# The third pair of an FFN's first chunk in the seven-product form, with a wait per token sum

### What is the reference?

```python
D_MODEL, D_FF = 1024, 2816

def swiglu(h, w_in, w_out):
    gate, up = jnp.split(h @ w_in, 2, axis=-1)
    return (jax.nn.silu(gate) * up) @ w_out

def macaron_half(x, g_pre, g_post, w_in, w_out):
    return x + FFN_RES_SCALE * rms_norm(swiglu(rms_norm(x, g_pre), w_in, w_out), g_post)
```

### Which lines change?

`SUMMED_FROM` goes from (3, 1) to (2, 1): in the first chunk the third pair is also in the seven-product form. The number of such pairs in that chunk becomes odd (nine), so the load counters are worked out by `raw_of`, and the loops get one tile behind them. The one wait of TensorE for all four token remainders ahead of the first such pair becomes four waits, one ahead of each product that needs one. In the tile that prepares the first such pair (both chunks), ScalarE and VectorE work in another order: the gate's split goes ahead of that of the first two weight sums; ScalarE makes the up half's high part before the hidden tile's and the last weight sum's high part after it; VectorE makes the last weight sum after the product with silu. VectorE makes the token remainders in that tile, in the order first, second, third, fourth.

```diff
--- before.py
+++ after.py
@@ -608,7 +608,7 @@
                 src = lambda half: w_in[:, :, c * FF_K * P + half * D_FF:c * FF_K * P + half * D_FF + P]
             return lambda sp: sp_pair(sp, n, src)
 
-        SUMMED_FROM = (3, 1)
+        SUMMED_FROM = (2, 1)
         SUMMED = sum(FF_K - first_j for first_j in SUMMED_FROM)
         A_BANK, B_BANK, E_BANK = 0, 2, 7
         FFN_NORM = (0, 2, 3, 5)
@@ -619,6 +619,11 @@
         def summed_base(f, c):
 
             return f * SUMMED + (FF_K - SUMMED_FROM[0]) * c
+
+        def raw_of(f, c, m):
+
+            slot, in_chunks = m % 2, [(FF_K - first_j + 1 - m % 2) // 2 for first_j in SUMMED_FROM]
+            return slot, 16 * (f * sum(in_chunks) + sum(in_chunks[:c]) + m // 2 + 1)
 
         def token_half(buf, k, a):
 
@@ -704,7 +709,11 @@
                         (first_pair_of(f"ffn{f}", c + 1) if c + 1 < FF_CHUNKS else load_next)(sp)
                     sp_row(sp, i, r0, h0, w_out[(c * FF_K + k) * P:(c * FF_K + k + 1) * P, n * 512:(n + 1) * 512])
 
-        def pe_summed(pe, n, q):
+        def pe_summed(pe, n, q, f=None):
+
+            def token_sum(i):
+                if f is not None:
+                    pe.wait_ge(s_tlo, 4 * f + i)
 
             def product(bank, weights, tokens, fresh):
                 for k in range(KD // 2):
@@ -728,17 +737,21 @@
             product(A_BANK, of_pair(0, 0), half(0, 0), True).then_inc(s_prod, 1)
             pe.wait_ge(s_sum_lo, q * 2 + 1)
             after_first(pe, s_joined, q, 3, 2)
+            token_sum(1)
             product(E_BANK, of_sum((s12_hi, s12_lo), 0), of_sum(first), True).then_inc(s_prod, 1)
             pe.wait_ge(s_moved, q * 4 + 1)
+            token_sum(2)
             product(B_BANK, of_sum((s12_hi, s12_lo), 1), of_sum(second), False).then_inc(s_prod, 1)
             product(A_BANK, of_pair(0, 1), half(1, 0), False).then_inc(s_pair_mm[0], 1)
             pe.wait_ge(s_pair_lo[1], n + 2)
             pe.wait_ge(s_moved, q * 4 + 3)
+            token_sum(3)
             product(B_BANK, of_pair(1, 0), of_sum(third), False).then_inc(s_prod, 1)
             pe.wait_ge(s_sum_lo, q * 2 + 2)
             pe.wait_ge(s_moved, q * 4 + 2)
             product(E_BANK, of_sum((s4_hi, s4_lo)), half(1, 1), False).then_inc(s_prod, 1)
             pe.wait_ge(s_joined, q * 3 + 1)
+            token_sum(4)
             product(B_BANK, of_pair(1, 1), of_sum(fourth), False).then_inc(s_pair_mm[1], 1)
 
         def pe_ffn(pe, f, m, m_next):
@@ -750,8 +763,7 @@
                 pe_first_pair(pe, n0, None if c else m)
                 for j in range(1, p):
                     pe_pair(pe, n0 + j)
-                pe.wait_ge(s_tlo, 4 * (f + 1))
-                pe_summed(pe, n0 + p, k0)
+                pe_summed(pe, n0 + p, k0, f if c == 0 else None)
                 with pe.Fori(0, FF_K - p - 1) as i:
                     pe_summed(pe, i + (n0 + p + 1), i + (k0 + 1))
 
@@ -805,9 +817,8 @@
                     summed = j + 1 == p
                     act.activation(warm[:, :], eps[:, 0:1], ACT.Silu)
                     if summed:
+                        act_hi0(act, 0, n0 + p, raw_of(f, c, 0)[1])
                         act_hi12(act, k0)
-                        act_hi0(act, 0, n0 + p, k0 // 2 * 16 + 16)
-                        act_hi4(act, k0)
                     else:
                         act_split_pair(act, 0, n0 + j + 1)
                     act.wait_ge(s_pair_mm[0], n0 + j + 2)
@@ -818,10 +829,12 @@
                         for dst, src in two_banks(flat_silu, 0, m):
                             ins = act.activation(dst, src, ACT.Silu)
                         ins.then_inc(s_pair_read[0], 1)
+                    if summed:
+                        act_hi2(act, 0, n0 + p, k0)
                     act.wait_ge(s_pair_read[1], n0 + j + 2)
                     act.activation(halves(hid_hi, j), hid[:, :, :], ACT.Copy).then_inc(s_hid_hi, 1)
                     if summed:
-                        act_hi2(act, 0, n0 + p, k0)
+                        act_hi4(act, k0)
                     else:
                         act_split_pair(act, 1, n0 + j + 1)
 
@@ -856,11 +869,16 @@
                     act_token_sums(act, f)
                 for j in range(1 - c, p):
                     tile(j)
-                summed_tile(p, n0 + p, k0, 1, False, k0 // 2 * 16 + 16)
+                slot, raw = raw_of(f, c, 1)
+                summed_tile(p, n0 + p, k0, slot, False, raw)
                 with act.Fori(0, (FF_K - p) // 2 - 1) as i:
                     for u in range(2):
-                        summed_tile(i * 2 + (p + 1 + u), i * 2 + (n0 + p + 1 + u), i * 2 + (k0 + 1 + u), u, False,
-                                    i * 16 + (k0 // 2 * 16 + 32))
+                        slot, raw = raw_of(f, c, 2 + u)
+                        summed_tile(i * 2 + (p + 1 + u), i * 2 + (n0 + p + 1 + u), i * 2 + (k0 + 1 + u), slot, False,
+                                    i * 16 + raw)
+                if (FF_K - p) % 2:
+                    slot, raw = raw_of(f, c, FF_K - p - 1)
+                    summed_tile(FF_K - 2, n0 + FF_K - 2, k0 + FF_K - p - 2, slot, False, raw)
                 for half in range(2):
                     act.sem_inc(s_pair_raw[half], 16 * (FF_K - p))
                 act_split_row(act, 0, r0, h0)
@@ -938,11 +956,12 @@
                 def tile(j, m=None):
                     summed = j + 1 == p
                     if summed:
-                        dve_sums(dve, 0, k0, k0 // 2 * 16 + 16)
+                        dve_sums(dve, 0, k0, raw_of(f, c, 0)[1])
+                        dve_lo_pair(dve, 0, 0, n0 + p)
                         dve_lo12(dve, k0)
-                        dve_lo_pair(dve, 0, 0, n0 + p)
-                        dve_sum4(dve, 0, k0)
-                        dve_lo4(dve, k0)
+                        if c == 0:
+                            dve_token_low(dve, f, 0)
+                            dve_token_low(dve, f, 2)
                     else:
                         dve_split_pair(dve, 0, n0 + j + 1)
                     dve.wait_ge(s_pair_mm[1], n0 + j + 2)
@@ -954,20 +973,20 @@
                         for (dst, src), (left, _) in zip(two_banks(flat_hid, 2, m), two_banks(flat_silu, 0, m)):
                             ins = dve.tensor_tensor(dst, left, src, ALU.mult)
                         ins.then_inc(s_pair_read[1], 1)
-                    beside_tokens = c == 0 and j == 1
-                    if beside_tokens:
-                        dve_token_low(dve, f, 1)
+                    if summed:
+                        dve_sum4(dve, 0, k0)
                     dve.wait_ge(s_hid_hi, hb + j + 1)
                     dve.tensor_tensor(halves(hid_lo, j), hid[:, :, :], halves(hid_hi, j).bitcast(F32),
                                       ALU.subtract).then_inc(s_hid_lo, 1)
-                    if beside_tokens:
-                        dve_token_low(dve, f, 2)
                     if summed:
                         dve_lo_pair(dve, 0, 1, n0 + p)
+                        if c == 0:
+                            dve_token_low(dve, f, 1)
+                        dve_lo4(dve, k0)
+                        if c == 0:
+                            dve_token_low(dve, f, 3)
                     else:
                         dve_split_pair(dve, 1, n0 + j + 1)
-                    if beside_tokens:
-                        dve_token_low(dve, f, 3)
 
                 def summed_tile(j, n, q, slot, last, raw=None):
 
@@ -1003,14 +1022,18 @@
                     dve_high_tokens(dve, f)
                     tile(0, FFN_NORM[f])
                     dve_token_sums(dve, f)
-                    dve_token_low(dve, f, 0)
                 for j in range(1 - c, p):
                     tile(j)
-                summed_tile(p, n0 + p, k0, 1, False, k0 // 2 * 16 + 16)
+                slot, raw = raw_of(f, c, 1)
+                summed_tile(p, n0 + p, k0, slot, False, raw)
                 with dve.Fori(0, (FF_K - p) // 2 - 1) as i:
                     for u in range(2):
-                        summed_tile(i * 2 + (p + 1 + u), i * 2 + (n0 + p + 1 + u), i * 2 + (k0 + 1 + u), u, False,
-                                    i * 16 + (k0 // 2 * 16 + 32))
+                        slot, raw = raw_of(f, c, 2 + u)
+                        summed_tile(i * 2 + (p + 1 + u), i * 2 + (n0 + p + 1 + u), i * 2 + (k0 + 1 + u), slot, False,
+                                    i * 16 + raw)
+                if (FF_K - p) % 2:
+                    slot, raw = raw_of(f, c, FF_K - p - 1)
+                    summed_tile(FF_K - 2, n0 + FF_K - 2, k0 + FF_K - p - 2, slot, False, raw)
                 dve_split_row(dve, 0, r0)
                 dve_split_row(dve, 1, r0)
                 summed_tile(FF_K - 1, n0 + FF_K - 1, k0 + FF_K - 1 - p, None, True)
```

### Where does the old version spend its time?

The page is one execution under the profiler, slowest core; times in us unless marked ns, Lnnn a source line. Parts: engine busy times, 40 slices in busy tenths (PEclk is TensorE's granted clock), DMA queues, the critical chain, the costliest instruction groups (busy, mean ns, idle before and its releaser), DMA issues. The chain is left out here.

```text
span 2552.5 us, 46136 instructions
## 1 busy us (share of the span) xinstructions
PE 2473.5 (97%) x18577; PEld 2255.0 (88%) x18577; DVE 1477.9 (58%) x2075; ACT 1070.2 (42%) x1876; POOL 110.1 (4%) x104
## 2 busy tenths in 40 slices
PE   8999999999879998999999999999999999999998
PEld 7998998999658886998899899899989779988997
DVE  7743764433636765874475587347562378744754
ACT  5531543222635653553254445225342444522542
POOL 0000001000102221000000100000010010000001
PEclk9999999999999999999999999999999999999999
DMA  4332324223470003332223422222323232322332
GB/s 132 83 95 62 84 80 133 66 74 89 142 235 20 3 14 116 91 91 71 79 83 99 149 86 80 87 79 82 116 81 106 66 104 84 91 73 76 83 110 104
DMA packets 285467, 229.44 MB, mean 90 GB/s; under 512 B 24924, under 2 KB 237046, under 8 KB 285320
## 3 DMA queue, kind: packets, MB, share of 16 engines
q1 hardware_dynamic: 285320, 227.38, 29.8%
HBM read 212.43 MB, written 14.91 MB: 89 GB/s over the span
## 5 line engine op out<-in xcount | busy, mean ns | idle before, releaser
L534 PE MATMUL ps<-row_hi,hid_hi 128*128 128x512 f32 x880 | 345.4, 392 | 0.0
L534 PE MATMUL ps<-row_hi,hid_lo 128*128 128x512 f32 x880 | 344.4, 391 | 0.0
L534 PE MATMUL ps<-row_lo,hid_hi 128*128 128x512 f32 x880 | 344.3, 391 | 0.0
L467 ACT ACTIVATE row_hi<-row_raw 128x512 fp32r<-128x512 f32 x200 | 124.2, 629 | 372.5 <-DMA row_raw<-in_ffn_w_out_dram 245.6
L475 DVE TENSOR_TENSOR row_lo<-row_raw,row_hi 128x512 fp32r<-128x512 f32 x200 | 141.5, 720 | 224.9 <-ACT row_hi L467 224.4
L534 PEld LDWEIGHTS ps<-row_lo,hid_hi 128*128 128x128 f32 x880 | 165.1, 188 | 36.8
L534 PEld LDWEIGHTS ps<-row_hi,hid_hi 128*128 128x128 f32 x880 | 165.2, 188 | 35.9
L534 PEld LDWEIGHTS ps<-row_hi,hid_lo 128*128 128x128 f32 x880 | 165.1, 188 | 35.8
L712 PE MATMUL ps<-act_hi,pair_hi 128*128 128x320 f32 x576 | 178.0, 309 | 3.6 <-ACT silu L816 3.6
L712 PE MATMUL ps<-t_lo,pair_hi 128*128 128x320 f32 x576 | 178.1, 309 | 0.0
L712 PE MATMUL ps<-act_lo,pair_hi 128*128 128x320 f32 x576 | 178.1, 309 | 0.0
(11 more groups left out here) (449 smaller groups left out, 5777.8 us busy)
## 6 DMA issues: line engine op xcount, KB each, us to landing
pair_raw<-in_ffn_w_in_dram SPq DMA_DIRECT2D x104, 512.0 KB, 5.0
row_raw<-in_ffn_w_out_dram SPq DMA_DIRECT2D x160, 256.0 KB, 3.0
ring_raw<-in_ffn_w_in_dram SPq DMA_DIRECT2D x72, 512.0 KB, 5.2
pair_raw<-in_even_w_in_dram SPq DMA_DIRECT2D x22, 512.0 KB, 3.8
x_memory<-x SPq DMA_DIRECT2D x15, 512.0 KB, 2.6
x<-x_memory SPq DMA_DIRECT2D x15, 512.0 KB, 4.4
norm_buf<-in_norm_g_dram SPq DMA_DIRECT2D x12, 512.0 KB, 5.4
x<-in_x_prompt_dram SPq DMA_DIRECT2D x8, 512.0 KB, 5.3
```

The costliest lines, as they stand in the source:

```text
L467: act.activation(row_hi[i % n][:, :], raw, ACT.Copy).then_inc(s_row_hi, 1)
L534: mm = pe.matmul(ps[:, bank, :], a[:, k, t * P:(t + 1) * P], w[i % n][:, :], start=(k == 0 and w is row_hi and a is left_hi), stop=(k == k ...
```

### How fast was the old version?

| | |
|---|---|
| time, median of 3 runs | 2550.25 us (2550.14 to 2554.11) |
| the profiled execution: its own time, its span | 2554.33 us, 2552.5 us |
| granted TensorE clock, mean | 0.994 of full speed |
| TensorE matmuls busy | 2473.5 us, 97% of the span, 18577 instructions |
| VectorE busy | 1477.9 us, 58% |
| ScalarE busy | 1070.2 us, 42% |
| matmuls of the seven-product form (L712) on the chain that ended last | 9% of the span |
| matmuls of plain pairs (L486) on that chain | 1% |

### What happened to the run time?

The kernel needs nearly the same time, 0.33% more.

The changed kernel takes 2561.96 us (median of 6 runs, 2558.38 to 2563.53) against 2550.71 us before, timed beside it (6 runs, 2549.11 to 2554.11): ratio 1.0033, 95% interval 1.0018 to 1.0049. It is slower by 11.3 us by the medians (a quotient of 1.0044) and by 8.4 us by the ratio; the interval holds both, about 5 to 12 us.

What follows compares the result with a forecast made beforehand. TensorE was taken to set the time in each FFN's first chunk, with 4.8 us of waits for late VectorE work against 1.9 us saved. 4 x 2.9 - 3.6 = +8 us gave 2558 us, range 2543 to 2566 us.

Steps and rivals of the forecast that it cites:

- slower was held the likeliest: Whole kernel: slower by over 0.2%, chance 0.58; faster by over 0.2% had 0.22, within 0.2% had 0.2.
- The saving: First chunk of each FFN: the third pair's conversion takes 1.89 us off TensorE, 7.6 us over four FFNs.
- the bank copy's end: Fourth FFN's first chunk, second pair: copy ends at 2148.9 us, TensorE wants it at 2146.9 us, a 2.0 us wait.
- the join's: Same chunk: VectorE reaches its join near 2158.7 us, TensorE wants it at 2155.9 us, about 2.8 us more wait.
- The two waits: First chunk of each FFN: TensorE's waits for bank copy and join, 2.0 and 2.8 us, added to 4.8 us.
- the wait for silu: Second chunk: silu ahead of the third weight sum should remove this TensorE wait, 3.6 us.
- the sum: Whole kernel: 2.9 us worse in each of four first chunks, less 3.6 us in the second chunks, +8 us.

### Why was the prediction right, and the term that it lacked?

The kernel became slower, by a ratio of 1.0033 (medians of 2550.71 and 2561.96 us), because making the third pair's sums and splits beside the second pair alone is more work than VectorE can do in that time: TensorE, which saved 7.6 us of products, waits 17.0 us for VectorE's results and what follows from them, and the granted clock falls behind three of the four longer waits. The forecast was 2558 us, in a range of 2543 to 2566 us, and slower was held the likeliest.

- **The saving is real.** A pair was put at 14.21 us in the plain form and 12.32 us in the other. With the four token remainders cut to a quarter (which leaves out the low part of the token sums), and all else of the change in place, the kernel took 0.9943 of the time before (0.9919 to 0.9967), so neither the odd tile nor the loads nor the products cost what was lost.
- **The cause is VectorE's queue.** The prediction let VectorE follow its program from the end of the token sums, and put the bank copy's end at 2148.9 us and the join's at about 2158.7 us, 2.0 and 2.8 us after TensorE wants them. In the changed kernel's trace the copy starts at 2149.19 us and takes 0.42 us, the join starts at 2158.97 us and takes 0.48 us, and the waits are 1.65 and 2.5 us, in every FFN alike. Both ends are about 0.7 us later there because the whole FFN starts 0.8 us later. With the remainders cut to a quarter, 0.2 us of the copy's waits and 2.1 us of the join's were left of 6.6 and 10.1 us.
- **The two waits are not two causes.** The prediction added them, which is right for the total, as the second was counted from where TensorE stands after the first. With the product with silu put ahead of one remainder the copy's wait was gone, but the join's rose from 10.1 to 12.8 us and the ratio stayed at 1.0044 (1.0023 to 1.0066). With the join put ahead of the next pair's sums its wait was gone, but TensorE waited 8.1 us for the next pair's gate split, and the ratio was 1.0020 (1.0006 to 1.0035). In both orders that were tried the lateness stayed; it lies in the amount of VectorE's work between the token sums and the second pair of this form, and the order decided where TensorE met it.
- **The second chunk gains, as forecast.** The prediction took 3.6 us off for the wait for silu, which the new order removes. With that order in the second chunk alone, and the first as before, the kernel took 0.9984 of the time before (0.9972 to 0.9997). From start to start the four second chunks gained 4.5 us, somewhat more; a wait of the profile counts from the end of the matmul ahead, 0.31 us after its start, while at full pace the next would start after 0.147 us.
- **What the sum lacked is the clock.** The prediction summed 4 x 2.9 - 3.6 = +8 us at one pace of TensorE. From start to start in the two traces the four first chunks lost 17.4 us and the second chunks gained 4.5 us, +12.9 us. Of the 17.4 us, 4.6 us are the three falls of the granted clock (1.3 to 1.8 us each), for which the sum had no term. The other 12.8 us are 3.2 us per FFN in place of 2.9; with the 1.9 us saved that is 5.1 us lost per FFN where the waits were put at 4.8, so this term was nearly right. That the forecast lies as near as it does to the measured 8.4 us (by the ratio) to 11.3 us (by the medians) is in part luck. The share of the clock is read from one execution; no run kept the waits and held the clock up.

What VectorE's operations took in these traces made the sum possible: a remainder of 1280 elements per partition took 1.49 us and one of 320 took 0.48 us, and in a row the starts of the longer ones lay 1.40 us apart. The Trainium skill, "VectorE: DVE Perf Modes", in its section on the TRN2 errata, gives (N + 151) / 0.96 ns for an fp32 addition of this kind; for these subtractions it would be 1.49 and 0.49 us, and the traces agree.

### What carries over to other kernels?

When work is taken from the engine that sets the time, count what the helpers must now finish in the shorter stretch: here 1.9 us of products saved per FFN was paid for with 4.25 us of waits and a slower clock behind most of them, as VectorE's work that in the trace fills the stretch from 2139.64 to 2154.09 us lost the 14.21 us of a plain pair to hide under. If a wait moves when the order is changed but the time that TensorE loses hardly does, suspect the helper's amount of work, and test it as here with a kernel that does less of it. Ask also what a wait of some microseconds does to TensorE's clock: its cost goes on behind its end.

### What did the runs show of the hardware?

The granted clock fell to 1.2 GHz behind waits of TensorE for VectorE. In the changed kernel, where a wait of 1.65 us and, some 7 us later, one of 2.5 us stand in each first chunk, it fell in three of the four; with a last wait of 3.2 us in four of four, with one of 2.0 us in two of four, and with waits of 0.5 us or less in none. The starts of nine to twelve 128x320 products were then about 0.267 us apart in place of 0.147 us; a fall cost 1.3 to 1.8 us. The Trainium skill, "TensorE: Matmul & The Clock Gate", section "Back-to-back issue gap", gives N / 1.2 ns at the lower level for a matmul by itself, 0.267 us for 320 columns, and the trace agrees; at the higher level its N / 2.4 + 2.5 ns would be 0.136 us, where these fp32r matmuls with a weight load each take 0.147 us. Why the fall stayed out in one of the four first chunks is not settled by these runs.
